# Eight value-row buffers and four dot-row buffers, in place of six and six, in one stretch of a decoder step with a PEER mixer

### What does this kernel compute?

```python
def block_fn(args):
    xb, eb, gb = args
    u = peer_u[eb]
    act = jax.nn.gelu(jnp.einsum('thkd,td->thk', u, xb, preferred_element_type=jnp.float32))
    return jnp.einsum('thk,thkd->td', (gb * act).astype(xb.dtype), peer_v[eb])
```

### Which lines change?

Ten row buffers (0 to 3, 4 to 7, 8 and 9) and two spare ones (10, 11) exist before the second pass has ended. Between the first value row and the last dot row of tile 1, dot rows had buffers 0 to 3, 8 and 9, and value rows 4 to 7, 10 and 11. Buffers 8 and 9 now go to the value rows there. Before the first value row dot rows have 0 to 3, 8 to 11 (and later 4 to 7) as before; from the third tile on dot rows have 8 and 9 again. The order of the gathers, the marks, and the work on every engine stay as they are.

```diff
@@ -268,7 +268,8 @@
 
 
 GATHERS = gather_order()
-BASE_U, BASE_V, SPARE, LATE_U, LATE_V = (0, 1, 2, 3, 8, 9), (4, 5, 6, 7), (10, 11), (12, 13, 14, 15), (16, 17, 18, 19)
+BASE_U, BASE_V, SHARED, SPARE = (0, 1, 2, 3), (4, 5, 6, 7), (8, 9), (10, 11)
+LATE_U, LATE_V = (12, 13, 14, 15), (16, 17, 18, 19)
 N_ROWS = 20
 AFTER_ATT = sum(4 for key in SIDE[:side_done(SSD_MARK - 1)] if key[0] == "dots")
 
@@ -282,13 +283,13 @@
     used, count, plan = {}, {}, {}
     for at, key in enumerate(GATHERS):
         if key[0] == "u":
-            allowed = BASE_U + (SPARE if at < first_v else LATE_U if at >= first_late else ())
+            allowed = BASE_U + SPARE + SHARED if at < first_v else BASE_U + (SHARED + LATE_U if at >= first_late else ())
             if lent <= at < first_v:
                 allowed += BASE_V
         else:
-            allowed = BASE_V + SPARE + (LATE_V if at >= first_late else BASE_U if at > last_u else ())
+            allowed = BASE_V + SPARE + (LATE_V if at >= first_late else SHARED + (BASE_U if at > last_u else ()))
             if at > end_u:
-                allowed += BASE_U + LATE_U
+                allowed += BASE_U + SHARED + LATE_U
         b = min(allowed, key=lambda b: used.get(b, (-1,))[0])
         count[b] = count.get(b, 0) + 1
         plan[key] = b, 16 * count[b], used[b][1] if b in used else None
```

### Where does the old version spend its time?

How to read it: one execution, slowest core, us unless ns; L and a number is a source line. 1 busy time by engine, 2 the same in 40 slices (tenths; PEclk the granted TensorE clock), 3 DMA queues, 4 the chain that set the end, 5 groups by cost and what they waited for, 6 DMA issues and landing times.

```text
span 2801.3 us, 24314 instructions
## 1 busy us (share of the span) xinstructions
PE 1940.7 (69%) x8534; PEld 1145.2 (41%) x8534; DVE 1485.6 (53%) x3349; ACT 481.4 (17%) x1274; POOL 1193.4 (43%) x1195
## 2 busy tenths in 40 slices
PE   7988999869989996478755766995124235333786
PEld 3444677648666555456533434563001001000212
DVE  3344357751128878678866443032898976643001
ACT  1123155531011223133311100011000100000001
POOL 1111002100005435434355565546577776777672
PEclk9997699979999996789887887997557556556897
DMA  5645246534339877756577998999999999999993
GB/s 215 215 140 182 98 156 217 192 112 165 135 119 375 289 257 269 286 182 244 205 291 274 355 362 314 410 409 361 388 397 409 407 409 382 406 392 319 363 381 150
DMA packets 189848, 786.63 MB, mean 281 GB/s; under 512 B 22336, under 2 KB 26624, under 8 KB 178464
## 3 DMA queue, kind: packets, MB, share of 16 engines
q0 software_dynamic: 161408, 588.44, 56.9%
q1 hardware_dynamic: 17296, 173.98, 16.2%
q10 hardware_dynamic: 11024, 22.66, 2.2%
HBM read 757.41 MB, written 27.59 MB: 280 GB/s over the span
## 4 chain that ended last, share of the span: by engine, by line
PE 35%; DVE 18%; DMA 16%; POOL 11%; issue 6%; ACT 3%; ACTq 0%; POOLq 0%; DVEq 0%
PE bank L2536 14%; POOL mem L1462 11%; DMA mem<-in_peer_v,mem 10%; DVE mem L2335 7%; DMA mem<-in_peer_u,mem 5%; PE bank L2786 5%; PE bank L778 4%; PE bank L2556 3%; PE bank L2706 2%; DVE mem L1987 2%; PE pair L2833 1%; PE bank L829 1%; DMA head_out<-mem 1%; PE bank L796 1%; PE bank L2798 1%
## 5 line engine op out<-in xcount | busy, mean ns | idle before, releaser
L1462 POOL DMA_INDIRECT mem<-in_peer_u,mem x528 | 585.9, 1110 | 741.8 <-DVE mem L2335 367.5
L2786 PE MATMUL bank<-mem 128*32 128x512 f32 x2048 | 358.6, 839 | 584.2 <-DMA mem<-in_peer_v,mem 582.6
L1462 POOL DMA_INDIRECT mem<-in_peer_v,mem x528 | 522.4, 989 | 287.5 <-issue 146.7
L2536 PE MATMUL bank<-mem 128*128 128x264 f32 (+1 forms) x2688 | 621.3, 392 | 16.0 <-DVE mem L2005 13.8
L2536 PEld LDWEIGHTS bank<-mem 128*128 128x128 f32 x2688 | 520.3, 195 | 126.9 <-issue 28.2
L2786 PEld LDWEIGHTS bank<-mem 128*32 128x32 f32 x2048 | 75.7, 136 | 823.0 <-issue 818.6
L2335 DVE CUSTOM_DVE_ANT_0 mem<-mem,pair 128x1024 f32<-128x1024 f32 x256 | 302.6, 1217 | 167.1 <-DMA mem<-in_peer_u,mem 130.4
L2335 DVE CUSTOM_DVE_ANT_1 mem<-mem 128x1024 f32<-128x1024 f32 x256 | 301.3, 1222 | 94.3 <-DMA mem<-in_peer_u,mem 91.6
L778 PE MATMUL bank<-mem 128*128 128x512 f32 x576 | 266.1, 619 | 2.8 <-DVE mem L664 1.8
L778 PEld LDWEIGHTS bank<-mem 128*128 128x128 f32 x576 | 114.2, 202 | 144.5 <-issue 143.2
L2556 PE MATMUL bank<-mem 128*128 128x512 f32 x256 | 117.3, 612 | 0.0
(11 more groups left out here) (334 smaller groups left out, 2209.0 us busy)
## 6 DMA issues: line engine op xcount, KB each, us to landing
mem<-in_stream SPq DMA_DIRECT2D x74, 2048.0 KB, 9.3
mem<-in_peer_u,mem POOLq DMA_INDIRECT x528, 8.3
mem<-in_peer_v,mem POOLq DMA_INDIRECT x528, 9.5
mem<-in_cache POOLq DMA_DIRECT2D x32, 256.0 KB, 5.0
mem<-in_state_ssm POOLq DMA_DIRECT2D x16, 512.0 KB, 5.7
mem<-bc_spill POOLq DMA_DIRECT2D x8, 1024.0 KB, 5.1
out_ssm_sample<-mem POOLq DMA_DIRECT2D x16, 512.0 KB, 5.0
out_kv<-mem ACTq DMA_DIRECT2D x9, 512.0 KB, 10.1
```

Of the source, the lines that this page charges most:

```text
L1462: nc.gpsimd.indirect_dma_start(buf, None, ins[table], bass.IndirectOffsetOnAxis(idx, 0)).then_inc(arrived, 16)
L2536: last = nc.tensor.matmul(out[:, cols], w[:, width * k + P * t:width * k + P * t + P], src[:, k, cols], start=(k == 0), stop=(k == n_k - 1))
L2786: last = nc.tensor.matmul(acc[half][32 * j:32 * j + 32, :], wide[(group // 8) % 2][:, at:at + 32], row_buf[ROWS["v", i][0]][:, 512 * half: ...
```

### How fast was the old version?

| | |
|---|---|
| median of 3 | 2803.13 us (2802.52 to 2804.01) |
| the profiled execution's own time | 2803.1 us |
| span in the profile | 2801.3 us |
| PE busy | 1940.7 us (69%) |
| DVE busy | 1485.6 us (53%) |
| POOL busy | 1193.4 us (43%) |
| `peer_v` gathers (x528), PE's idle time ended by them | 582.6 us |
| mean granted clock of PE, share of full speed | 0.814 |

### What was expected?

From about 1350 to 1740 us no engine is full; POOL, DVE and PE wait on rows and buffers. A loss of about 16 us less a gain of perhaps 10 gives about +6 us: 2809 us, range 2782 to 2832 us.

### Faster or slower?

Run time stayed within half a per cent, up by 0.5%.

The changed kernel took 2818.24 us (median, 2805.9 to 2829.16), the kernel before 2803.22 us beside it. The ratio is 1.005, with a 95% interval of 1.0036 to 1.0064, that is 14.0 us (10.1 to 17.9). It is slower by half a per cent, clear of the noise.

What follows compares the result with a forecast made beforehand.

Steps and rivals of the forecast that it cites:

- Direction and mechanism: 1350 to 1740 us: slower (0.44); eight issues, not four, follow the dots, last row landing some 4 to 6 us later.
- The net: Whole kernel: loss of about 16 us against a gain of perhaps 10 us, about +6 us.
- the loss: 1393 to 1550 us: some seven groups released by dots lose 4 to 5 us each, about 16 us.
- half hidden: 1393 to 1550 us: perhaps half of the seven groups' 4 to 5 us each is hidden.
- The gain: 1550 to 1750 us: the opened value-buffer loop fills perhaps 10 of 18 us of idle DMA time.
- The bound: 1550 to 1750 us: DMA share 0.91 leaves 18 us of the 200 idle for the gain.
- The place of the gain: 1550 to 1750 us, where eight buffers open the loop of 1645 to 1683 us; perhaps 10 us.
- The strongest way to the other side: PE is behind; eight buffers take most of POOL's 82.6 us wait for PE; kernel 2782 us; faster 0.39.
- That the loss would last to the end: From 1750 us on: nothing is made up, so the net of about +6 us stays to the end.
- The share as its reason: From 1750 us on the DMA share is 1.00, so transfers make up nothing of the loss.

Runs made afterwards that it cites:

- The exchange in the merge part alone: Against the kernel before: six and six buffers in the state-space part, eight value and four dot buffers from dot row 72 of tile 1 on; 2800.31 us, ratio 0.9992.

### Why the kernel became slower, and what the prediction had right

The main cause: with four dot-row buffers the value rows came too late, because POOL issues all rows in one order and each value row stands behind a dot row that had to wait for the dots of the quarter just before. Measured by themselves, two dot buffers less (four dot, six value, two empty) put the first value group whose place is behind the last dots back by 34.6 us. With each value row four places sooner in POOL's order the same loss of two buffers cost 9.2 us. So 25.4 of the 34.6 us come from the value rows' place behind held-back dot rows. What was lost can be seen on PE: ahead of the first eight value groups it waited 68.0 us for value rows in place of 51.1 us, with 14.2, 10.1, 13.7 and 12.2 us before every second group; with the same buffers and each value row four places sooner these four waits were 0.0, 0.9, 0.0 and 0.0 us. Two more value buffers gave 20.7 us back (19.5 us in the sooner order). The balance at the first group behind the last dots is +13.9 us in the profiles, and the measured ratio gives +14.0 us.

- Direction and mechanism were right, though the direction was nearly an even bet: 0.44 for slower, 0.39 for faster, in a range of 2782 to 2832 us that held both. The prediction said that eight issues in place of four would follow the dots, and that the last value row would land 4 to 6 us later. At value group 7 (counted from 0) the row was issued 13.7 us after the dots' start in place of 7.2 us, and the group began 5.8 us later relative to the dots.
- The net was forecast at +6 us and came out at +14. The step that was mis-sized is the loss, put at 16 us (seven groups at 4 to 5 us each, half of it hidden) in the state-space part alone. With the two dot buffers taken away and nothing given back, it was 21.1 us up to the end of that part. The "half hidden" came near: the delay grew at every second group. Read from the program, not tried by itself: the products stand in PE's line among its state-space work, and the dots in DVE's, so a late row holds up both. Another 13.5 us came in the merge part, where the forecast had no loss at all. By stretches, the forecast had +16 and then -10 us; the changed kernel had +19.7 and then -5.8 us.
- The gain was put at about 10 us, from 18 us of idle transfer time in the kernel before. Two value buffers gave 20.7 us. The bound had been read from the kernel with six dot buffers; with four the transfers are idle for more, a share of 0.86 from 1550 to 1750 us (28 us), and there was that much more to win back. Both terms were forecast at about half their size, and part of the two errors cancelled: that the net came within 8 us is in part luck.
- The place of the gain was right: 1.4 us of the 20.7 came in the state-space part, the rest behind it. There POOL's wait for PE fell from 37.0 to 7.5 us when the value rows had eight buffers in place of six, at four dot buffers.
- The strongest way to the other side was that PE is behind and eight buffers take most of POOL's 82.6 us of waiting for PE. Of those, 46.7 us did go, but POOL's wait for DVE grew by 54.8 us. POOL's rows wait in one line, for DVE and PE in turn, and a wait that ends sooner for one can be waited again for the other. The size of one of the two waits is no gain by itself.
- That the loss would last to the end was right: +13.9 us at the end of the stretch, +13.5 us at the last dot row of the fourth tile, +16.3 us at the end, with the transfers at a share of 1.00 from 1750 to 2000 us. The share as its reason was not tested, and a lead did not last in full, as said below.
- The exchange in the merge part alone, where it should have gained, changed nothing that could be measured (ratio 0.9992, 0.997 to 1.0013; 3.2 us in the profile).

Left open: what the remaining 9.2 us of four dot buffers in the sooner order are made of, what the lower granted clock of the first stretch (0.71 for 0.80) adds, and why a lead shrinks. The sooner order with eight value and four dot buffers, 35.6 us ahead of the kernel before at the end of the stretch, is only 24.0 us ahead at the kernel's end (33.3 us are still there at the last dot row of the fourth tile). With six and six in the sooner order 25.3 us became 14.7 us, and with six value and four dot buffers 16.2 us became 8.1 us.

### What carries over to other kernels?

When one queue issues for two consumers in a fixed order, take the last row that a consumer needs and write down what each row ahead of it waits for. A buffer of its own does not help a row that stands behind one released only just before its use. Here moving the value rows four places forward, at no cost in memory, took 16 us off the kernel before (ratio 0.9943, 0.9926 to 0.996). It also turned the exchange of buffers, at the end of the stretch in one trace each, from 13.9 us lost into 10.3 us gained; in the times the ratio is 0.9896 with the exchange (0.9848 to 0.9945), whose interval overlaps the one without, so there that gain is likely but not shown. The Trainium skill, "Trainium Kernel Development and Optimization", section "Best Practices", advises to double-buffer so that transfers overlap computing; eight buffers for value groups of four are that, and they were worth 20.7 us, but the dot buffers that paid for them cost 34.6 us.

### What was not expected of the hardware?

The first dot of tile 1 starts between 1255.6 and 1271.3 us in eight traces, though ahead of it these kernels differ in no work, order or wait (some buffers are only taken in another order); why is not known. Counted from that dot, executions with the same plan agree within 0.4 us at value group 8 and within 2.6 us at the groups ahead of it. In a kernel of 2.8 ms a change of 14 us is better read from such marks than from two spans, which here differ by 6.5 us (2801.3 and 2807.8 us).
